# Final norm of a hybrid encoder layer: the product with the norm's weights on GpSimd, the scaling on ACT

## The diff under test

DVE keeps the sums and the reciprocal. GpSimd, after its gathers, multiplies each unit's finished sum `fx` by the weights `fgrow` into `fy[0]`. ACT, behind the square and the root of the next unit, scales `fy[0]` by the reciprocal back into `fx` and issues the store. A new semaphore `f_gain` counts the products.

```diff
         def y_final(act, c):
+            r = frames(c)
+            act.wait_ge(x_recip, 2 * UNITS + c + 1)
+            act.wait_ge(f_gain, c + 1)
+            act.activation(fx[c][r, :], fy[0][c][r, :], ACT.Copy, scale=small_sb[r, 16 + c:17 + c])\
+               .then_inc(x_scaled, 1)
             act.wait_ge(x_scaled, 2 * UNITS + c + 1)
             act.dma_start(O["y"][c * P:c * P + frames(c).stop, :], fx[c][frames(c), :]).then_inc(f_out, 16)
 
-        def normed(dve, c):
+        def norm_factor(dve, c):
             r = frames(c)
             dve.wait_ge(x_root, 2 * UNITS + c + 1)
             dve.reciprocal(small_sb[r, 16 + c:17 + c], small_sb[r, 8 + c:9 + c]).then_inc(x_recip, 1)
-            dve.wait_ge(x_recip, 2 * UNITS + c + 1)
-            dve.scalar_tensor_tensor(fx[c][r, :], fx[c][r, :], small_sb[r, 16 + c:17 + c], fgrow[r, :], ALU.mult,
-                                     ALU.mult).then_inc(x_scaled, 1)
...
                 if c > 0:
-                    normed(dve, c - 1)
-            normed(dve, UNITS - 1)
+                    norm_factor(dve, c - 1)
+            norm_factor(dve, UNITS - 1)
...
                         fy[k][c][0:rows, :], None, scr_y[:, :],
                         bass.IndirectOffsetOnAxis(slot_y[0:rows, k * UNITS + c:k * UNITS + c + 1], axis=0))\
                         .then_inc(f_y[c], 16)
+            pool.wait_ge(f_x, 16 * (UNITS + 1))
+            for c in range(UNITS):
+                r = frames(c)
+                pool.wait_ge(f_sum, 2 * c + 2)
+                pool.tensor_tensor(fy[0][c][r, :], fx[c][r, :], fgrow[r, :], ALU.mult).then_inc(f_gain, 1)
```

More of the change, by code:

```diff
@@ L779, in encoder_layer @@
         o_kept, f_sum = sem("o_kept"), sem("f_sum")
-        f_out = sem("f_out")
+        f_out, f_gain = sem("f_out"), sem("f_gain")
         def frames(c):
```

## What the kernel has to compute

```python
def rmsnorm(x, g):
    xf = x.astype(jnp.float32)
    r = lax.rsqrt(jnp.mean(xf * xf, axis=-1, keepdims=True) + EPS)
    return (xf * r * g.astype(jnp.float32)).astype(x.dtype)
...
x = x + hier_moe(rmsnorm(x, norm2_g[l]), ...)    # two experts' outputs, weighted, per token
...
return rmsnorm(x, final_g), ...                  # x: 576 tokens x 1024, float32
```

## Where the time went without the edit

| | before |
|---|---|
| median of 3 runs | 1318.86 us (1317.7 to 1319.15) |
| profiled execution, its own time | 1318.79 us |
| its span in the profile | 1317.1 us |
| PE busy | 1167.2 us (89%) |
| DVE busy | 785.0 us (60%) |
| ACT busy | 546.3 us (41%) |
| GpSimd busy | 124.2 us (9%) |

### One profiled run, no edit

How to read it: one execution, slowest core, us unless ns; L and a number is a source line. 1 busy time by engine, 2 the same in 40 slices (tenths; PEclk the granted TensorE clock), 3 DMA queues, 4 the chain that set the end, 5 groups by cost and what they waited for, 6 DMA issues and landing times.

```text
span 1317.1 us, 20972 instructions
## 1 busy us (share of the span) xinstructions
PE 1167.2 (89%) x7926; PEld 1039.2 (79%) x7926; DVE 785.0 (60%) x954; ACT 546.3 (41%) x716; POOL 124.2 (9%) x166
## 2 busy tenths in 40 slices
PE   4999999999999999999989999980798888888870
PEld 3999999999999999999989999980555555555540
DVE  4447376474664746647465544337577777777746
ACT  4433332332323323233231322241567676777742
POOL 0021030110301203002030000004000000000003
PEclk9999999999999999999989999995899999999995
DMA  5252132221312222122202335443899999999946
GB/s 182 65 170 83 69 99 68 88 94 67 100 58 96 81 81 94 64 96 80 83 25 76 104 123 172 184 173 144 295 351 347 348 351 349 348 347 349 347 160 216
DMA packets 49993, 218.06 MB, mean 166 GB/s; under 512 B 6273, under 2 KB 8929, under 8 KB 37441
## 3 DMA queue, kind: packets, MB, share of 16 engines
q1 hardware_dynamic: 39904, 191.69, 42.2%
q0 software_dynamic: 4688, 17.66, 3.9%
q10 hardware_dynamic: 5360, 8.17, 1.7%
HBM read 191.08 MB, written 31.00 MB: 169 GB/s over the span
## 4 chain that ended last, share of the span: by engine, by line
PE 63%; DVE 9%; issue 9%; ACT 8%; POOL 6%; DMA 3%; ACTq 1%; SPq 0%; DVEq 0%; POOLq 0%
PE proj L617 21%; PE proj L1352 8%; PE wideB L1373 7%; PE proj L1002 5%; ACT ehi L1426 4%; PE wideA L386 4%; PE proj L943 3%; PE wideB L380 3%; PE wideA L1339 2%; PE small L1002 2%; POOL qg L574 1%; PE proj L1361 1%; POOL scr_rows L1807 1%; DVE hid L1501 1%; PE small L420 1%
## 5 line engine op out<-in xcount | busy, mean ns | idle before, releaser
L617 PE MATMUL proj<-xnh,whi 128*128 128x288 f32 x1152 | 346.9, 301 | 7.5 <-DVE xnl L1895 7.4
L617 PE MATMUL proj<-xnl,whi 128*128 128x288 f32 x1152 | 346.0, 300 | 0.0
L617 PE MATMUL proj<-xnh,wlo 128*128 128x288 f32 x1152 | 344.5, 299 | 0.0
L1431 DVE TENSOR_TENSOR elo<-eraw,ehi 128x4096 fp32r<-128x4096 f32 x64 | 214.4, 3352 | 64.5 <-ACT ehi L1421 64.5
L617 PEld LDWEIGHTS proj<-xnh,whi 128*128 128x128 f32 x1152 | 217.0, 188 | 8.6 <-issue 6.8
L617 PEld LDWEIGHTS proj<-xnl,whi 128*128 128x128 f32 x1152 | 217.2, 189 | 0.0
L617 PEld LDWEIGHTS proj<-xnh,wlo 128*128 128x128 f32 x1152 | 216.9, 188 | 0.2
L629 DVE TENSOR_TENSOR wlo<-wraw,whi 128x1024 fp32r<-128x1024 f32 x72 | 92.2, 1280 | 43.0 <-ACT whi L625 43.0
L1421 ACT ACTIVATE ehi<-eraw 128x4096 fp32r<-128x4096 f32 x32 | 116.1, 3630 | 1.0
L1352 PE MATMUL proj<-ehi,xbh 128*80 128x512 f32 x256 | 103.1, 403 | 4.8 <-issue 2.9
L625 ACT ACTIVATE whi<-wraw 128x1024 fp32r<-128x1024 f32 x72 | 75.8, 1053 | 67.9 <-PE proj L617 61.6
(11 more groups left out here) (316 smaller groups left out, 2132.6 us busy)
## 6 DMA issues: line engine op xcount, KB each, us to landing
wraw<-in_w_in SPq DMA_DIRECT2D x72, 512.0 KB, 3.3
eraw<-in_w_gate SPq DMA_DIRECT2D x32, 1024.0 KB, 5.8
eraw<-in_w_up SPq DMA_DIRECT2D x32, 1024.0 KB, 9.1
eraw<-in_w_down SPq DMA_DIRECT2D x32, 1024.0 KB, 9.0
wraw<-in_w_out SPq DMA_DIRECT2D x24, 512.0 KB, 3.6
xb<-scr_rows SPq DMA_DIRECT2D x32, 320.0 KB, 8.8
scr_y<-yout SPq DMA_DIRECT2D x32, 320.0 KB, 9.0
grow<-scr_row POOLq DMA_DIRECT2D x8, 640.0 KB, 4.3
```

Of the source, the lines that this page charges most:

```text
L617: mm = pe.matmul(out, w[:, kc, :], x[:, kc, hh * HALF:(hh + 1) * HALF], start=(j == 0), stop=(j == 23))
L1431: dve.tensor_tensor(elo[k][:, cols], eraw[k][:, cols], ehi[k][:, cols].bitcast(F32), ALU.subtract)\
```

## A guess before measuring

The prediction took DVE and GpSimd taking turns as the bound: from 1300.1 us, products (12.25 us) and sums (6.5 us) end about 1318.85, the last store starts near 1319.9, 6.2 us later; likeliest 1325.0 us, range 1320.5 to 1328.5.

## On the chip

Run time stayed within half a per cent, up by 0.35%.

| | before | after |
|---|---|---|
| median of 8 runs | 1319.7 us (1317.7 to 1322.34) | 1324.49 us (1320.98 to 1327.17) |
| ratio to the kernel before | | 1.0035, 95% interval 1.0025 to 1.0046 |
| profiled execution, its own time | 1318.79 us | 1325.24 us |
| its span in the profile | 1317.1 us | 1323.4 us |
| start of the first sum | 1292.58 us | 1293.96 us |

What follows compares the result with a forecast made beforehand.

Steps and rivals of the forecast that it cites:

- DVE as the bound, freed of its scalings: Last stage: DVE is the bound; the change takes five scalings of 1.29 us each off it.
- The rule read from an earlier stage: GpSimd products and DVE operations with two SBUF operands exclude each other; a 640-column product took 2.54 us instead of 1.55.
- The sum: Last stage: five products (12.25 us) and five sums (6.5 us) take turns from 1300.1 us; last store 6.2 us later.
- The way to the other side: Last stage: engines overlap, products end at 1311.6, ACT at 1312.7, time about 1318 us; chance of same 0.12, faster 0.04.

## Review

### Why the prediction was right

The kernel became 4.8 us slower, and the main cause is shown: a GpSimd product and a DVE sum, each with two operands in SBUF, excluded each other. Four of DVE's ten sums took 3.2 to 3.4 us instead of 1.29, and the stage's last scaling ended 26.07 us after its first sum started, instead of 21.07. When one operand of the sums of the last three units was copied to PSUM beforehand, by an ACT that was idle, and nothing else was eased, every sum took 1.26 to 1.29 us again and every product 2.35, and the stage's last scaling fell to 20.83 us. With three products added to the kernel before, whose results nothing used, the same figure rose from 21.07 to 26.82, and the time from 1319.79 to 1325.41.

**DVE as the bound, freed of its scalings.** Right as far as it goes: five scalings of 1.29 us left DVE. They bought nothing, since DVE's sums were held up by 8.0 us (20.8 for 12.8) in their place.

**The rule read from an earlier stage.** Right. The forecast took it from a GpSimd product of 640 columns that took 2.54 us beside a two-operand subtraction on DVE and 1.55 us beside a reduction, while that subtraction took 1.99 us for 1.28 (a mean of 72 that includes such waits; the median is 1.22). The ends fit turns: GpSimd's product ahead of it, the line below, was no longer than a product alone, and the subtraction, issued while that one ran, ended 1.1 us after its end.

```profile
426.23 1.56 POOL L572 TENSOR_TENSOR decay<-decay,const 128x640 f32<-128x640 f32 x1
```

Turns are also what the last stage shows. The Trainium skill, SBUF — State Buffer, section "Summary: rules for kernel authors", states that of a DVE operation with two SBUF inputs and a GpSimd operation that reads SBUF, the one to issue second fully blocks until the first has finished; this trace agrees for the sum that was issued 0.04 us after a product and ended 1.1 us after that product's end.

**The sum.** The forecast had the last scaling's end 6.2 us later, and 5.0 was measured. Counted from each trace's first sum, the last scaling was to end at 27.3 us (1319.9 - 1292.58) and ended at 26.07. The turns began at 7.2 us instead of 7.5 (1301.18 - 1293.96 against 1300.1 - 1292.58). Five sums and five products took 17.1 us (1301.19 to 1318.27) instead of 18.75. A product was taken as 2.45 us, scaled from 640 columns (1.55 x 1.6 is really 2.48), and took 2.35 alone; and a sum held up by a whole product took 3.2 to 3.4 us, not the 3.75 of a whole product and a whole sum, for the one that had waited was shorter once it had its turn. Against that, the last scaling didn't start at the last product's end, 1318.27, but at 1318.88, since ACT still had the scaling and the store of the unit before to do: a wait of 0.6 us that the forecast left out. ACT's pass took 1.15 us instead of 1.06.

That the measured 1324.49 us lies so near the forecast 1325.0 is in part luck: the loss in the stage was put 1.2 us too high, and the kernel before, 1318.86 us over the three runs that the forecast had, came to 1319.7 over eight.

**The way to the other side.** The forecast held that without exclusion the time would be about 1318 us. With the sums reading one operand from PSUM it was 1318.77, not distinguishable from the kernel before (ratio 0.9974 to 1.0011). That way had the last scaling right behind the last product, and this failed: the stage gained 0.24 us, where the products' end would have allowed about 1.6 (1310.28 + 1.15 is 19.4 us after that trace's first sum, against 21.07), because ACT with its five added passes became the next bound at 2.99 us for each unit.

**What ACT's part costs by itself.** With the product kept on DVE and only the scaling on ACT, the stage's last scaling ended 0.97 us later than before and the time was 1.0005 of before (0.9988 to 1.0022). So moving the scaling alone is no gain either: behind the last square, ACT has the scaling and the store of the unit before to do ahead of the last scaling.

### What to carry to other kernels

Before work goes from DVE to GpSimd, look at what DVE runs in that stretch: where its operations read two operands from SBUF and GpSimd's do too, as in these runs, the two take turns, and the work has only moved to an engine that is slower at it (2.35 us for the product that took DVE 1.23). The trace of before can have the evidence already, as here: a subtraction of 1.99 us, where the median of its kind is 1.22, beside a product of 2.54 us that took 1.55 elsewhere. With one operand of DVE's in PSUM the two engines ran side by side here; then look for the next bound, here ACT's 2.99 us for each unit.

### What the runs showed of the hardware

Two things were not in the forecast. The turns went in the order of asking: GpSimd's product, when it had been waiting for a sum to end, came before DVE's next sum each time, so DVE with sums in a row did not keep GpSimd out. In the changed kernel the product issued at 1300.65 went ahead of the sum issued at 1301.21, 0.03 us after the sum before it had ended. In the kernel before with added products, the product issued at 1300.26 went ahead of the sum issued at 1300.85, while DVE's operation before that sum still ran. The operations that paid for it were four sums of 3.19 to 3.41 us in the one kernel, and two sums and a scaling of 3.25 to 3.37 us in the other. And an operation that waited for its turn was shorter once it had it: the sum issued at 1311.15 ended 1.1 us after the product's end, where it takes 1.29 us alone. Why it is shorter is not shown.
